# Turn parts ahead of gating, latent scaling and weight parts on VectorE and ScalarE in a hybrid attention layer

**Profile.** How to read it: one execution, slowest core, us unless ns; L and a number is a source line. 1 busy time by engine, 2 the same in 40 slices (tenths; PEclk the granted TensorE clock), 3 DMA queues, 4 the chain that set the end, 5 groups by cost and what they waited for, 6 DMA issues and landing times.

```text
span 238.5 us, 3989 instructions; the slowest of 8 cores (234.8 to 238.5 us)
## 1 busy us (share of the span) xinstructions
PE 224.6 (94%) x1432; PEld 204.4 (86%) x1432; DVE 174.2 (73%) x289; ACT 156.8 (66%) x339; POOL 46.6 (20%) x76
## 2 busy tenths in 40 slices
PE   7898999999999949999888999999999999999993
PEld 6597999999989948999877979898889888888883
DVE  0275799744998847869987997786866778799445
ACT  3747778579898767498936575766768462567021
POOL 5000100002076545148260000000000004150000
PEclk9999999999999997999979999999999999999999
DMA  5998889995585998343003910000570457480013
GB/s 169 284 327 279 229 276 260 330 309 199 201 256 224 263 311 287 96 166 99 3 0 108 335 45 3 0 0 21 161 262 0 156 200 265 120 315 8 0 64 112
DMA packets 13651, 40.20 MB, mean 169 GB/s; under 512 B 1928, under 2 KB 3880, under 8 KB 13628
## 3 DMA queue, kind: packets, MB, share of 16 engines
q1 hardware_dynamic: 12624, 38.87, 50.2%
q10 hardware_dynamic: 816, 0.92, 1.2%
q0 software_dynamic: 192, 0.16, 0.3%
HBM read 38.50 MB, written 1.44 MB: 168 GB/s over the span
## 4 chain that ended last, share of the span: by engine, by line
PE 75%; DVE 10%; DMA 5%; issue 4%; ACT 4%; SPq 1%; DVEq 0%
PE bank L1407 17%; PE bank L1408 16%; PE bank L1409 16%; PE bank L1444 8%; PE bank L1431 8%; PE bank L1584 4%; DMA xs_raw<-in_xt 3%; DVE w_lo L1068 2%; PE bank L1509 2%; PE bank L1573 2%; DMA w_raw<-in_w_tiles 2%; PE bank L1572 2%; DVE bank L1269 1%; ACT w_hi L811 1%; DVE wt_lo L1068 1%
## 5 line engine op out<-in xcount | busy, mean ns | idle before, releaser
L1407 PE MATMUL bank<-u_hi,w_hi 128*128 128x256 f32 (+1 forms) x128 | 39.9, 312 | 1.2 <-DVE w_lo L1068 1.2
L1408 PE MATMUL bank<-u_lo,w_hi 128*128 128x256 f32 (+1 forms) x128 | 39.3, 307 | 0.0
L1409 PE MATMUL bank<-u_hi,w_lo 128*128 128x256 f32 (+1 forms) x128 | 39.2, 306 | 0.0
L811 ACT ACTIVATE w_hi<-w_raw 128x1024 fp32r<-128x1024 f32 x26 | 27.2, 1053 | 3.1 <-DMA w_raw<-in_w_tiles 3.1
L1068 DVE TENSOR_TENSOR w_lo<-w_raw,w_hi 128x1024 fp32r<-128x1024 f32 x20 | 26.0, 1310 | 4.0 <-ACT w_hi L811 3.9
L1407 PEld LDWEIGHTS bank<-u_hi,w_hi 128*128 128x128 f32 x128 | 25.6, 200 | 2.6 <-DVE w_lo L1068 1.9
L1409 PEld LDWEIGHTS bank<-u_hi,w_lo 128*128 128x128 f32 x128 | 25.6, 200 | 0.8
L1408 PEld LDWEIGHTS bank<-u_lo,w_hi 128*128 128x128 f32 x128 | 25.5, 199 | 0.7
L1444 PE MATMUL bank<-w_lat,x_hi 128*128 128x384 f32 x64 | 19.6, 367 | 0.7 <-issue 0.7
L811 ACT ACTIVATE wt_hi<-bank 128x512 fp32r<-128x512 f32 x18 | 10.6, 595 | 11.6 <-PE bank L1584 11.6
L1068 DVE TENSOR_TENSOR wt_lo<-bank,wt_hi 128x512 fp32r<-128x512 f32 x18 | 12.4, 689 | 5.6 <-ACT wt_hi L811 5.2
(11 more groups left out here) (260 smaller groups left out, 671.5 us busy)
## 6 DMA issues: line engine op xcount, KB each, us to landing
w_raw<-in_w_tiles SPq DMA_DIRECT2D x29, 512.0 KB, 5.9
x_raw<-in_xt SPq DMA_DIRECT2D x12, 512.0 KB, 11.4
rows<-in_x_rows SPq DMA_DIRECT2D x6, 512.0 KB, 8.5
rows_more<-in_x_rows SPq DMA_DIRECT2D x6, 512.0 KB, 7.9
xs_raw<-in_xt SPq DMA_DIRECT2D x3, 512.0 KB, 9.6
w_more_raw<-in_w_tiles SPq DMA_DIRECT2D x3, 512.0 KB, 4.8
w_spare_raw<-in_w_tiles SPq DMA_DIRECT2D x2, 512.0 KB, 3.4
x_own<-in_x_own SPq DMA_DIRECT2D x1, 1024.0 KB, 6.3
```

The source lines that it names most:

```text
L811: nc.scalar.activation(out, src, ACT.Copy, scale=scale).then_inc(done, 1)
L1407: nc.tensor.matmul(out, w_h, v_h, start=(first and i == 0), stop=False)
L1408: nc.tensor.matmul(out, w_h, v_l, start=False, stop=False)
L1409: ins = nc.tensor.matmul(out, w_l, v_h, start=False, stop=(last and i == len(triples) - 1))
```

**Starting point.**

| | us |
|---|---|
| time, median of 3 runs (range) | 242.44 (240.57 to 243.46) |
| profiled execution: its own time | 240.33 |
| profiled execution: span of the slowest core, core 5 | 238.5 |
| spans of the 8 cores | 235.1, 237.6, 234.8, 236.4, 236.7, 238.5, 235.1, 236.7 |
| granted TensorE clock of the 8 cores (mean, of full) | 0.999, 0.983, 1.0, 0.999, 0.985, 0.984, 0.993, 0.991 |
| busy on core 5: TensorE | 224.6 (94%) |
| busy on core 5: VectorE, ScalarE | 174.2 (73%), 156.8 (66%) |

**Task.**

```python
u = rms_norm(h, pre_norm[i])
z = u @ w_in[i]          # cq 256, ckv 128, k_rope 64, g_mla 512, q_s 512, k_s 128, v_s 128, g_swa 512
o_mla = mla_attention(cq, ckv, kr, ...) * silu(g_mla)      # 4 heads, dense, chunk-causal
o_swa = swa_attention(q_s, k_s, v_s, sinks, rel_bias) * silu(g_swa)   # 8 heads, window of 2 chunks of 64
y = concatenate([o_mla, o_swa], -1) @ w_out[i]
h = h + rms_norm(y, post_norm[i])
e = rms_norm(p[i] @ ple_proj[i], ple_norm[i])
h = h + sigmoid(h @ ple_gate[i]) * e

def swa_attention(q, k, v, sinks, rel_table):
    s = einsum('bnqhgd,bnkhd->bnhgqk', q, kb) * 64**-0.5 + bias      # 128 keys of 2 chunks
    pr = softmax(concatenate([s, sink], -1), -1)[..., :-1]
    return einsum('bnhgqk,bnkhd->bnqhgd', pr, vb)

def mla_attention(cq, ckv, k_rope, q_norm, w_uq, kv_norm, w_ukv):
    q_nope, q_pe = split(rms_norm(cq, q_norm) @ w_uq)
    k_nope, v = split(rms_norm(ckv, kv_norm) @ w_ukv)
    s = (q_nope . k_nope + rope(q_pe) . rope(k_rope)) * 192**-0.5    # masked to the chunks up to its own
    return softmax(s) @ v
```

**Change tried.** The offsets of some parts change, and with them the order of the lists of VectorE and ScalarE; no instruction is added or taken away, and TensorE's list stays. win_turn_high/low and kt_low come earlier after their turn; win_gate, win_high and win_low come 1.3 us later after their local output; latent_scale of each key block comes 1.7 us later; the weight of the gate projection gm 2 stands 0.4 us earlier in the lists, for its load, its high and its low part.

```diff
--- before.py
+++ after.py
@@ -153,9 +153,9 @@
     "gs": [(2.0, "gate_tanh"), (2.9, "gate")],
     "gm": [(0.2, "gate_tanh"), (0.2, "gate")],
     "sws": [(0, "win_scores"), (3.5, "win_exps"), (5.4, "win_inverse"), (5.7, "win_normalise")],
-    "swt": [(0.2, "win_turn_high"), (0.9, "win_turn_low")],
-    "swo": [(1.0, "win_gate"), (1.9, "win_high"), (2.7, "win_low")],
-    "kt": [(0.0, "kt_high"), (0.6, "kt_low")],
+    "swt": [(-0.1, "win_turn_high"), (0.5, "win_turn_low")],
+    "swo": [(2.3, "win_gate"), (3.2, "win_high"), (4.0, "win_low")],
+    "kt": [(0.0, "kt_high"), (0.4, "kt_low")],
     "kp": [(0, "kp_high"), (1.6, "kp_low")],
     "turn": [(0, "turn_high"), (0, "turn_low")],
     "bc": [(0.0, "gate_scale")],
@@ -171,10 +171,10 @@
 HIGH_ON_VECTOR = [("gate", 0)]
 
 LOADED_EARLIER = {("out", Y_LAST[0]): 10.0}
-EARLIER = {("out", Y_LAST[0]): 2.0, "proj": 3.0, "k": 0.0, "uq_nope": 2, "gate": 2, "gm": -1, "out": -1, "qs": 3, "cq": 1, "v": -1.5}
+EARLIER = {("out", Y_LAST[0]): 2.0, "proj": 3.0, "k": 0.0, "uq_nope": 2, "gate": 2, "gm": -1, ("gm", 2): -0.6, "out": -1, "qs": 3, "cq": 1, "v": -1.5}
 
 ROW_FIRST, ROW_EVERY, ROW_LEAD = 53.0, 3.9, 10.0
-KEYS = [(2.0, "block_norms"), (6.5, "latent_scale"), (8.7, "key_rope"), (9.6, "v_high")]
+KEYS = [(2.0, "block_norms"), (8.2, "latent_scale"), (8.7, "key_rope"), (9.6, "v_high")]
 
 V_LOW = [3.5, 1.5, 22, 34.5]
```

**After the run.** Slower: a run takes 2.3% more time than it did.

| | before | after |
|---|---|---|
| time, median of 4 runs (range), us | 241.68 (240.57 to 243.46) | 246.52 (245.92 to 247.11) |
| ratio after to before, 95% interval | | 1.023 (1.019 to 1.027) |
| span, median of the 8 cores of the profiled execution | 236.55 | 242.15 |
| busy on the slowest core: TensorE, VectorE, ScalarE | 224.6, 174.2, 156.8 | 226.2, 175.8, 156.5 |

What follows compares the result with a forecast made beforehand. TensorE walks a fixed list, with 2.72 us of waits where the change acts; 1.7 us of waits moved, about 0.9 us kept, so 242.4 - 0.9 = 241.5 us, between 239.4 and 243.5.

Steps and rivals of the forecast that it cites:

- The low part of a local turn, wt_lo, comes 1.7 us sooner, and the gate projection gm 2 begins 1.4 us sooner: VectorE and TensorE, 115 to 135 us: wt_lo first, at about 116.7; w_lo ends near 119.7; both waits mostly gone.
- The bank that k_lo frees is free near 124.9, against a start of the turn at 126.3 before, and so 0.9 us is kept: Next local turn on TensorE: despite gating and scaling behind w_lo, its bank is free in time; about 0.9 us kept.
- The clock in the sum: Clock only adds spread: profiled core's mean grant 0.984, its neighbours up to 1.0; no term in the sum.
- The strongest way to the other side: Delayed k_hi, k_rot and output parts hold TensorE: 1.6 us won against about 2.6 us new, 243.4 us; no separate chance.

**Why the prediction was wrong.**

The prediction was 241.5 us (239.4 to 243.5), 0.9 us faster. The kernel took 246.52, 2.3% slower (1.019 to 1.027).

**The main cause.** TensorE lost its time in two places, by the median of the cores 4.4 us around 120 us and 1.6 us ahead of it. The first and larger: the gating and the parts of the local outputs (0.89, 0.90 and twice 0.88 us on VectorE) and the latent scaling (0.99 us) moved behind a weight part and in front of k_lo, the low part of the key turn, whose bank the last local turn needs. TensorE stood 2.84 us for it on all eight cores, then ran at half its clock (126.05 to 132.46 us on core 3), and then waited 1.1 us instead of 0.2 for the exponentials of the first scores. With the gating and output offsets alone put back, the wait was 0.37 us, the time from the gating of gm 0 to the first turn of the probabilities fell from 26.3 to 24.2 us (21.9 before), and the ratio to the kernel before from 1.023 to 1.011. With these three offsets alone moved that time was 25.3 us and the ratio 1.009.

The second, around 80 us: the offset of the latent scaling holds for all four key blocks. There v_hi, the next reader of the scaled latents on ScalarE, waited 2.23 us for it on core 3 (1.3 to 2.2 us on the eight cores) and held the weight and query parts behind it. The row of the kernel after the change, ScalarE on core 3, 70 to 90 us:

```profile
ACT v_hi L811 <- DVE latent L1215: 2.2, 1, 2.2
```

Behind that TensorE waited longer for the low part of a weight (3.79 us instead of 0.95 on core 4), and the clock fell there on seven cores instead of three (on 27 of 32 cores in the four kernels in which v_hi waited near 80 us, on 16 of 48 in the other six). From the key weights' low parts near 74 us to the gating of gm 0 the four kernels took 40.8 to 41.2 us (median of the cores), the other six 38.2 to 40.6. The gating of gm 0 began at 115.0 to 116.1 us in the four (115.5 on average) and at 112.5 to 115.3 in the six (113.8 on average). Core 3 is the exception: its clock did not fall there, part of the wait took the place of one for weights from memory, and it reached the gating of gm 0 at the same time as before, which is why that core shows the first cause alone.

With the scaling alone moved the kernel was at 1.014 (1.006 to 1.023); there it cost in both places, 1.8 us ahead of the gating of gm 0 and 1.9 us behind it. With v_hi moved behind the scaling as well, the kernel was at 0.996 (0.992 to 1.001). So it is not the scaling that costs, but the reader left in front of other work.

**What was lost on core 3, in steps.** Core 3 is one of three cores on which the low clock lasted longest. The last local turn came 1.76 us later (124.29 to 126.05). From there to gm 3 it took 6.73 us instead of 4.49: 2.7 us by the clock, less 0.48 us by which the wait for the next wt_lo was shorter (0.65 for 1.13). From gm 3 to the first turn of the probabilities 8.91 us instead of 7.60, because the last output's parts now stand before the row maximum and the exponentials; TensorE waits 1.08 us for them instead of 0.22. Together 5.3 us; the core ended 5.4 us late.

**The low part of a local turn, wt_lo, comes 1.7 us sooner, and the gate projection gm 2 begins 1.4 us sooner.** Right. wt_lo began 1.67 us sooner on core 3 (1.65 instead of 3.31 us after the gating of gm 0). There the gate projection began at 119.35 instead of 120.59, 1.24 us sooner, and the wait for wt_lo before the first key turn was gone.

**The bank that k_lo frees is free near 124.9, against a start of the turn at 126.3 before, and so 0.9 us is kept.** This step failed, twice. The chain it followed was the one the trace shows, but it was priced too short. From the gating of gm 0 to the end of w_lo the count was nearly right (4.6 us, measured 4.8 on core 3). From there to the free bank it left 5.2 us, and the trace has 6.6: the two gatings and the scaling took 2.9 us where 2.5 was counted (the scaling 0.99 for 0.69), and VectorE stood idle 1.00 us for the gate tanh, with the second output's mix_lo (0.87 us) still to come in front of k_lo. So the bank was free 11.4 us after the gating of gm 0, not 9.8. And the 126.3 it was held against came from the slowest core, whose clock had fallen at 121 us (0.69 of full from 120 to 124). On core 3, at full clock, the same turn had begun 9.8 us after that gating. Against that core even the count as it stood leaves nothing to keep.

**The clock in the sum.** In the prediction it stood in the range only. TensorE was idle 0.68 and then 2.84 us, and all eight cores fell to the lower level behind that. Ten matmuls of constants in the place of the wait kept the clock at 1.00 on all cores until 140 us (two fell then, and lost 1.5 us each), and the ratio was 1.0145 (1.007 to 1.022) instead of 1.023 (1.019 to 1.027); the intervals overlap a little, the stretch in the traces was shorter on every core. The Trainium skill, "TensorE: Matmul & The Clock Gate", section "What's actually happening", states that the array runs at 1.2 GHz when idle or cold and at 2.4 GHz when busy; the traces agree, with 0.50 granted behind the wait and 1.00 where matmuls filled it.

**"The strongest way to the other side", 243.4 us.** This rival said that the delayed high and output parts hold TensorE for longer than the old waits did, and that the last output's low part frees its bank late for the first scores. Its mechanism was the first of the two causes. Its size was too small, since it had no clock in it, took the first scores to be held by the bank (0.16 us on core 3) and not by their exponentials (1.08 us), and knew nothing of the other key blocks.

**The latent scaling in the other blocks.** The prediction looked at one of the four places where the offset acts. ScalarE works its list in order, so v_hi in front of a late scaling stops everything behind it. The Trainium skill, "PSUM — Partial Sum Buffer", section "Engine vs sequencer instructions", says that the queues of ScalarE and VectorE are strictly first in, first out. In this trace ScalarE on core 3 was idle for 2.23 us in front of v_hi, with a weight part and q_win behind it in its list.

**What stays open.** The shares do not add up: gating alone gave 0.9%, scaling alone 1.4%, the turn parts alone 1.2%, together 2.3%. They share the same waits, and the gating of gm 0 began at 112.5 to 115.3 us in four kernels whose order of work is the same up to there. Each is one profiled execution, and how often the clock falls near 90 us (on none to six cores in these four) sets much of that spread; what decides it there is not shown. So the 1.6 us ahead of that gating is less sure than the 4.4 us behind it. For the turn parts alone, 1.3 us of the time behind that gating is seen in the trace; the rest of their 1.2% lies in this spread. The whole change with v_hi moved behind won back its part near 80 us and nothing near 125 us, and measured 1.020 (1.014 to 1.026), not clear of the 1.023 of the change itself. No kernel had both the gating back and v_hi behind.

**What to carry to other kernels.**

When parts of an in-order engine are reordered, list for each part moved back who reads it, and on which engine that reader stands in front of other work; move the reader too, or its engine stops. Look also at what the moved part used to fill: a gating that had run while VectorE would have waited for ScalarE left 1.0 us of idle time when it moved. An offset in a table acts wherever its kind occurs, so look at every place and not only at the one that it was tuned for. Compare start times of before and after on a core at full clock, and where a reordering makes new idle time of TensorE, count a lower clock behind it as a term of the sum, not as spread.

**What the runs showed of the hardware.**

The clock fell on all eight cores behind one idle time of 2.84 us, which was not expected. On core 3 the level then stayed at 0.50 for 6.4 us (126.05 to 132.46), in which TensorE had work but for one wait of 0.65 us. Two of eight cores of the kernel before were at about 0.66 on average from 120 to 125 us though they had stood no longer than the other six, so whether a core falls behind such short waits differs from core to core. With the scaling put back a wait of 1.8 us was followed by the fall on seven cores, with the gating moved alone waits of 1.4, 1.0 and 1.0 us on five. Near 87 us it fell on seven of eight cores behind waits of 2 to 5 us after the change, and not on core 3, which had waited 2.2 us. The same operation on VectorE did not always take the same time: w_lo (128x1024) took 1.21 to 1.98 us and the scaling (128x512) 0.68 to 1.02 us in these traces; what made the difference was not tested.
